# Cross attention in a two-block network: the previous head's scores, transposes and outputs placed between the chunks of the next head's dense units

### What is the reference?

```python
    hq = _rmsnorm(x, xa_pre_g)
    qx = (hq @ xa_w_q).reshape(b, s, XA_HEADS, XA_HEAD_DIM)
    kx, vx = jnp.split(_rmsnorm(mem, mem_norm_g) @ xa_w_kv, 2, axis=-1)
    m = mem.shape[1]
    kx = kx.reshape(b, m, XA_HEADS, XA_HEAD_DIM)
    vx = vx.reshape(b, m, XA_HEADS, XA_HEAD_DIM)
    sc = jnp.einsum('bqhd,bkhd->bhqk', qx, kx).astype(jnp.float32) * (XA_HEAD_DIM ** -0.5)
    p = jax.nn.softmax(sc, axis=-1).astype(vx.dtype)
    xo = jnp.einsum('bhqk,bkhd->bqhd', p, vx).reshape(b, s, D_MODEL) @ xa_w_o
    x = x + _rmsnorm(xo, xa_post_g)
```

### What was edited?

A head's scores no longer follow its last query unit. They stand in the next head's first unit (a key unit), one tile after each of chunks 1, 3, 5 and 7. The transposes stand in its fourth unit, one tile after each of chunks 0, 2, 4 and 6, and the outputs in its fifth unit, all after chunk 1. VectorE's `maxima` moves from before the `split_lo` of the head's last unit to the start of the next head, and `split_lo` of the fifth unit goes ahead of `finish`. ScalarE's program is not changed. After the last head, scores, transposes and outputs follow each other without units between.

```diff
             g, par, before = 2 * i + j, j % 2, (j + 1) % 2
             mem, h = [(mem_hi, mem_lo)], [(c.h_hi, c.h_lo)]
-            if project:
-                for u in range(3):
-                    multiply_tile(c, pe, i, 6 * j + u, 6 * j + u, mem, MEM)
+
+            def score(n):
+                if n == 0:
+                    wait_evacuated(c, pe, i, 6 * j - 2)
+                    wait_evacuated(c, pe, i, 6 * j - 1)
+                att.score_tile(pe, g - 1, n, lambda m: [(q[:, before, e, :], k_[:, before, e, :]) for e in range(2)])
+
+            def scores_between(chunk):
+                if chunk % 2:
+                    score(chunk // 2)
+
+            def turns_between(chunk):
+                if chunk % 2 == 0:
+                    att.transpose_tile(pe, g - 1, before, chunk // 2)
...
+            def outputs_between(chunk):
+                if chunk == 1:
+                    outputs()
+
+            if not project:
+                for n in range(NT):
+                    score(n)
+                pe.wait_ge(v_done, g + 1)
+                att.transposes(pe, g - 1, before)
+                outputs()
+                return
+            multiply_tile(c, pe, i, 6 * j, 6 * j, mem, MEM, between=scores_between if attend else None)
+            for u in (1, 2):
+                multiply_tile(c, pe, i, 6 * j + u, 6 * j + u, mem, MEM)
             if attend:
                 pe.wait_ge(v_done, g + 1)
-                att.transposes(pe, g - 1, before)
-            if project:
-                multiply_tile(c, pe, i, 6 * j + 3, 6 * j + 3, mem, MEM)
-            if attend:
-                att.outputs(pe, g - 1, lambda kt, e: v_tok[:, before, kt, e * P:(e + 1) * P])
...
-                att.scores(pe, g, lambda m: [(q[:, par, e, :], k_[:, par, e, :]) for e in range(2)])
+            multiply_tile(c, pe, i, 6 * j + 3, 6 * j + 3, mem, MEM, between=turns_between if attend else None)
+            multiply_tile(c, pe, i, 6 * j + 4, 6 * j + 4, h, norm=None if attend else norm,
+                          between=outputs_between if attend else None)
...
             g = 2 * i + j
+            if attend:
+                att.maxima(dve, g - 1, (j - 1) % 2)
             if project:
                 for u in range(2):
                     split_lo(c, dve, i, 6 * j + u)
             if attend:
                 weights(g - 1, (j - 1) % 2)
             if project:
-                for u in (2, 3):
+                for u in (2, 3, 4):
                     split_lo(c, dve, i, 6 * j + u)
             if attend:
                 finish(g - 1)
             if project:
-                split_lo(c, dve, i, 6 * j + 4)
-                att.maxima(dve, g, j % 2)
                 split_lo(c, dve, i, 6 * j + 5)
```

More of the change, by code:

```diff
@@ new lines, in turns_between, with outputs @@
+            def turns_between(chunk):
+                if chunk % 2 == 0:
+                    att.transpose_tile(pe, g - 1, before, chunk // 2)
+            def outputs():
+                att.outputs(pe, g - 1, lambda kt, e: v_tok[:, before, kt, e * P:(e + 1) * P])
+            def outputs_between(chunk):
[8 more added lines that the diff above has]
+                return
@@ new lines, in head @@
+            multiply_tile(c, pe, i, 6 * j + 4, 6 * j + 4, h, norm=None if attend else norm,
+                          between=outputs_between if attend else None)
+            wait_evacuated(c, pe, i, 6 * j + 2)
+            wait_evacuated(c, pe, i, 6 * j + 3)
+            pe.wait_ge(att.pt_done, 2 + g * NT)
+            for kt in range(2):
+                for e in range(2):
+                    mm = pe.transpose(v_bank[:, (2 * kt + e) * P:(2 * kt + e + 1) * P],
+                                      v[:, par, e, kt * P:(kt + 1) * P], c.ident[:])
@@ L2028, in _ @@
+            mm.then_inc(v_turned, 1)
+            multiply_tile(c, pe, i, 6 * j + 5, 6 * j + 5, h)
         heads_of(pe, head)
```

### Where does the old version spend its time?

One profiled execution on the slowest core, in us unless ns is written; L12 is line 12 of the kernel. 1 busy time (PEld: TensorE's weight loads), 2 busy tenths in 40 slices (PEclk: granted clock), 3 DMA queues, 4 the chain that ended last, 5 costly groups with the idle time before them and its releaser, 6 DMA issues. The chain is left out here.

```text
span 2879.0 us, 33597 instructions
## 1 busy us (share of the span) xinstructions
PE 2685.5 (93%) x12052; PEld 2139.9 (74%) x12052; DVE 1301.4 (45%) x1758; ACT 1071.5 (37%) x1677; POOL 184.8 (6%) x114
## 2 busy tenths in 40 slices
PE   7999999999999999996999988899799798799997
PEld 5887777788888888884666776777587587588885
DVE  7544453444443444324334346666624633533333
ACT  5444453232322323223555524444422443322321
POOL 1000000000001000012000001101302300100000
PEclk9999999999999999998999999999899899899998
DMA  3212212233333333331212122323133132133332
GB/s 118 69 52 85 66 59 80 81 96 100 95 92 100 95 100 95 93 100 55 66 59 59 57 92 96 101 73 109 64 97 97 64 96 74 51 96 100 95 93 82
DMA packets 69471, 241.20 MB, mean 84 GB/s; under 512 B 7968, under 2 KB 8992, under 8 KB 69264
## 3 DMA queue, kind: packets, MB, share of 16 engines
q1 hardware_dynamic: 69392, 240.14, 26.7%
HBM read 237.94 MB, written 2.16 MB: 83 GB/s over the span
## 5 line engine op out<-in xcount | busy, mean ns | idle before, releaser
L193 PE MATMUL acc<-h_hi,w_hi 128*128 128x512 f32 x2128 | 859.9, 404 | 25.4 <-PEq L230 17.1
L166 DVE TENSOR_TENSOR w_lo<-w_raw,w_hi 128x1024 fp32r<-128x1024 f32 (+1 forms) x422 | 513.9, 1218 | 798.4 <-ACT w_hi L155 798.2
L155 ACT ACTIVATE w_hi<-w_raw 128x1024 fp32r<-128x1024 f32 (+1 forms) x422 | 441.4, 1046 | 1102.0 <-PE acc L195 1098.6
L195 PE MATMUL acc<-h_hi,w_lo 128*128 128x512 f32 x2128 | 834.1, 392 | 0.0
L194 PE MATMUL acc<-h_lo,w_hi 128*128 128x512 f32 x2128 | 833.5, 392 | 0.0
L193 PEld LDWEIGHTS acc<-h_hi,w_hi 128*128 128x128 f32 x2128 | 402.6, 189 | 139.6 <-issue 53.1
L195 PEld LDWEIGHTS acc<-h_hi,w_lo 128*128 128x128 f32 x2128 | 402.4, 189 | 85.6
L194 PEld LDWEIGHTS acc<-h_lo,w_hi 128*128 128x128 f32 x2128 | 403.0, 189 | 84.6 <-issue 6.4
L193 PE MATMUL acc<-6_hid_hi,w_hi 128*128 128x512 f32 x352 | 136.9, 389 | 0.0
L194 PE MATMUL acc<-6_hid_lo,w_hi 128*128 128x512 f32 x352 | 136.9, 389 | 0.0
L195 PE MATMUL acc<-6_hid_hi,w_lo 128*128 128x512 f32 x352 | 136.9, 389 | 0.0
(11 more groups left out here) (436 smaller groups left out, 3536.1 us busy)
## 6 DMA issues: line engine op xcount, KB each, us to landing
w_raw<-in_w_gu SPq DMA_DIRECT2D x132, 512.0 KB, 3.5
w_raw<-in_w_down SPq DMA_DIRECT2D x48, 512.0 KB, 3.5
w_raw<-in_w_ssd SPq DMA_DIRECT2D x40, 512.0 KB, 3.5
w_raw<-in_w_swa SPq DMA_DIRECT2D x28, 512.0 KB, 3.5
w_raw<-in_w_gla SPq DMA_DIRECT2D x24, 512.0 KB, 3.5
w_raw<-in_w_da SPq DMA_DIRECT2D x24, 512.0 KB, 3.5
w_raw<-in_w_ssd_out SPq DMA_DIRECT2D x24, 512.0 KB, 3.5
w_raw<-in_w_xa SPq DMA_DIRECT2D x24, 512.0 KB, 3.6
```

Source lines behind the costliest of these rows:

```text
L155: c.nc.scalar.activation(c.w_hi[:, k % 2, 0:chunks * P], c.raw[:, k % 2, 0:chunks * P], ACT.Copy).then_inc(c.hi_done, 1)
L166: c.nc.vector.tensor_tensor(c.w_lo[:, k % 2, 0:chunks * P], c.raw[:, k % 2, 0:chunks * P], c.w_hi[:, k % 2, 0:chunks * P].bitcast(F32), AL ...
L193: pe.matmul(out, hi, x_hi[:, j, 0:cols], start=first, stop=False)
L195: mm = pe.matmul(out, lo, x_hi[:, j, 0:cols], start=False, stop=final)
```

### How fast was the old version?

| What | Before |
|---|---|
| median of 3 runs | 2881.31 us (2880.12 to 4579.12) |
| profiled execution, its own time | 2881.05 us |
| span of the profile | 2879.0 us |
| TensorE (PE) matmul busy | 2685.5 us, 93% |
| VectorE (DVE) busy | 1301.4 us, 45% |
| ScalarE (ACT) busy | 1071.5 us, 37% |
| GpSimd (POOL) busy | 184.8 us, 6% |
| high part of one unit's weights (line 155), mean | 1046 ns |
| low part of one unit's weights (line 166), mean | 1218 ns |
| granted TensorE clock from 2302 to 2412 us (share of full) | 1.00 |
| TensorE busy from 2302 to 2334 us | 29.77 of 32.00 us |
| VectorE, ScalarE busy from 2302 to 2334 us | 10.44, 12.52 us |

### What was predicted before the run?

TensorE was taken to bound the stretch, busy 29.77 of 32.00 us. The terms -6.5 + 3.3 + 3.6 summed to about +0.4 us, called nothing against 2881 us; forecast 2880.5 us, range 2875 to 2886 us.

### What happened to the run time?

Change in run time: -0.18%.

The kernel after the change takes 2873.47 us (median of 12 runs, 2869.48 to 2879.09), beside 2879.57 us for the kernel before in the same comparison. The ratio is 0.9982 with a 95% interval of 0.9974 to 0.9991: 0.18% faster, some 5.2 us (2.6 to 7.5); the two medians are 6.1 us apart. One run of the kernel before took 4579.12 us, and the ratio leaves such slow runs out. The change is within 2%, and clear of the noise.

What follows compares the result with a forecast made beforehand.

Steps and rivals of the forecast that it cites:

- Where the gain was looked for: Cross attention, 2302 to 2334 us: only TensorE's idle time around the moved tiles can be won, 6.5 us at most.
- The price of a return from an attention tile to dense matmuls: TensorE, first dense matmul behind a tile: about 0.2 us each, six more returns a head, 3.6 us lost in all.
- 4.3 us at the transposes: TensorE's waits at the transposes, 2.8 us for copies of earlier tiles and 1.5 us for the weights, should go.
- 2.2 us at the scores: TensorE's wait before the scores for the last query unit's copy: about 2.2 of 2.9 us can go; the last head keeps its wait.
- The new wait: Last score tile's reduction and exponential delay ScalarE's copy; the second unit waits about 1.1 us, three times, 3.3 us lost.
- The way to a slower kernel that the prediction named: Later copies delay refills; transposes, fourth and fifth units wait behind ScalarE, 3 us a head, giving 2890 us; no separate chance.

### Why was the prediction wrong?

**The outcome.** Between the first and the fourth transposes of the values, three heads of cross attention, the change is worth 4.9 us (101.70 to 96.84 us); the whole time fell by 5.2 us of 2880. The main cause is that TensorE no longer stands still around the transposes, which is worth 5.7 us in the three heads. With only transposes and outputs moved, three heads took 96.44 us, and the outputs as long as before (3.57 and 3.58 us a head); with only the scores moved, 101.63 us, the same as before. The prediction said 2880.5 us, no change, with a range down to 2875 us; the measured time is 2873.47 us. Its own sum, +0.4 us on the 2881.31 us known then, gives 2881.7 us, and the kernel before came out 1.7 us lower (2879.57 us) in the comparison: that much of the distance is not the change's.

**Where the gain was looked for: right.** TensorE bounds the stage, no matmul was added, and only its idle time around the moved tiles could be won. The idle times that it named went in all heads but the last.

**The price of a return from an attention tile to dense matmuls: wrong, and the main miss.** The prediction took 0.2 us for each of six more returns a head, 3.6 us in all, from the longer record of the first matmul behind the scores (0.47 us against 0.28). That is no price of changing over. It is time of the score tile, which the record puts on the matmul waiting behind it. With each score tile cut in two and twelve more returns, three heads took 96.05 us, 0.8 us less and not 2.4 us more; two halves took 0.86 us, as one tile did. For the scores the term is zero. For the transposes no run tests it alone; a whole tile of theirs, its return included, adds 0.23 us (lines below).

**The size of the gain: too small at the transposes.** The prediction summed TensorE's idle column: 4.3 us at the transposes, 2.2 us at the scores. That column counts from the modelled end of a matmul. The loss is seen from start to start. The timeline of the kernel before, TensorE around the transposes of one head (start, duration, instruction, idle time before; two of the four tiles use the bank `20_v_bank`):

```profile
2318.30 0.28 PE L195 MATMUL acc<-mem_h_hi,w_lo 128*128 128x256 f32 x1
2319.70 0.41 PE L1538 MATMUL 21_turn<-ident,21_s 128*128 128x128 f32 x2 [1.11 <-issue]
2319.94 0.41 PE L1538 MATMUL 20_v_bank<-ident,21_s 128*128 128x128 f32 x2
2320.73 0.41 PE L1538 MATMUL 21_turn<-ident,21_s 128*128 128x128 f32 x2 [0.38 <-ACT 21_pt L1550]
2321.01 0.41 PE L1538 MATMUL 20_v_bank<-ident,21_s 128*128 128x128 f32 x2
2321.17 0.36 PE L193 MATMUL acc<-mem_h_hi,w_hi 128*128 128x256 f32 x1
```

And of the kernel after, around one transposed tile:

```profile
2314.73 0.29 PE L195 MATMUL acc<-mem_h_hi,w_lo 128*128 128x256 f32 x1
2314.86 0.38 PE L1538 MATMUL 21_turn<-ident,21_s 128*128 128x128 f32 x2
2314.99 0.37 PE L193 MATMUL acc<-mem_h_hi,w_hi 128*128 128x256 f32 x1
2315.20 0.29 PE L194 MATMUL acc<-mem_h_lo,w_hi 128*128 128x256 f32 x1
```

Dense matmuls of this shape start 0.12 us apart. After the change a tile adds 0.23 us (2314.73 to 2315.20 us, less two such steps), so four tiles are worth 0.9 us. Before, 2.87 us passed from the last dense start to the next, plus 0.09 us up to the second, less 0.12 us and 0.9 us: 1.9 us lost, where the idle column shows 1.11 + 0.38 = 1.5 us. By the same working the three heads lost 1.9, 2.0 and 1.8 us: 5.7 us, not 4.3. A sentence of the Trainium skill fits this: "TensorE: Matmul & The Clock Gate", section "Step-by-step: what each phase is for", says that the drain of one matmul overlaps the fill of the next, so that the spacing of a stream is shorter than one matmul's latency. The trace agrees: records of 0.28 us start 0.12 us apart.

At the scores the start-to-start reading of the kernel before is this:

```profile
2304.94 0.39 PE L195 MATMUL acc<-h_hi,w_lo 128*128 128x512 f32 x1
2306.06 3.77 PE L1502 MATMUL 21_score<-20_k,20_q 128*128 128x256 f32 x16 [0.73 <-issue]
```

That is 1.12 us from start to start, where 0.23 us is the usual step, so 0.89 us lost a head. After the change it is 0.31 us where 0.12 us is usual, 0.19 us lost. The waits ahead of the scores gave 2.1 us in three heads, close to the 2.2 us forecast, but partly by luck: the idle column shows 0.73 us instead of 0.89 us, and the forecast took all of it to go, where 0.19 us stayed. The four tiles themselves also took 0.1 us a head less when set apart (3.61 to 3.51 us), which makes 2.4 us at the scores.

**The new wait: right.** It was forecast that the last score tile's reduction and exponential would hold up the first unit's copy, and make TensorE wait about 1.1 us at the end of the second unit, three times, 3.3 us. The trace has three idle times of 1.0 us ahead of the third unit. By starts, 1.29 us pass there after the change (2310.26 to 2311.55 us in the first of the three heads). The kernel before:

```profile
2315.30 0.28 PE L195 MATMUL acc<-mem_h_hi,w_lo 128*128 128x256 f32 x1
2315.48 0.36 PE L193 MATMUL acc<-mem_h_hi,w_hi 128*128 128x256 f32 x1
```

That is 0.18 us, so the wait costs 1.1 us a head; with the step behind it (0.20 against 0.19 us) that is 3.4 us in three heads. With the copy put ahead of the last exponential on ScalarE the three heads took 93.57 us, 3.27 us less. Moving the scores won nothing on balance: alone it left the three heads as they were (101.63 against 101.70 us), and on top of the moved transposes and outputs it cost 0.4 us (96.44 to 96.84 us). The way to a slower kernel that the prediction named, transposes and the fourth and fifth units held up by 3 us a head, did not show: in the three heads TensorE's waits hold nothing but the one for the low part.

**The sum.** Predicted: 6.5 us won, 3.3 and 3.6 us lost. Measured: 8.1 us won (5.7 and 2.4), 3.4 us lost, nothing further for the returns: 4.7 us less, of the 4.86 us in the trace. The remaining 0.2 us were not traced to a wait.

### What carries over to other kernels?

Before small matmuls are put between the chunks of a dense unit, follow the engines that are in program order behind them: here the copy of the dense unit stood behind the last tile's exponential, and swapping the two was worth another 3.3 us in three heads. Price a wait of TensorE by the spacing of starts, less the usual step of the same shape; the idle column and the record of the first matmul behind a tile both mislead. Compare two kernels of a long program by a stretch between two instructions that both have: here its heads agreed within 0.2 to 0.4 us, where the interval of the whole time is 2 to 3 us to either side. Then read the granted clock outside the stretch, which can hide such a gain in the whole time.

### What was not expected of the hardware?

Going back and forth between float32 score tiles and the dense matmuls on rounded operands costs TensorE nothing that these runs can see: with eight returns a head instead of four a tile still took 0.86 us. What looked like a changeover is the tail of a float32 tile, 0.19 us, which shows on the next matmul's record.

The granted clock behind the three heads was not the same from kernel to kernel, though the last head's tiles were, and TensorE's idle time of 6.1 us. With each score tile cut in two the stretch from the last transposes of the values to the next stage took 24.12 us at 0.86 of the full clock, after the change 22.65 us at 0.92, and with the copy ahead of the last exponential 21.31 us at 1.00. These are single executions, and the cause is open.
